# Reordered waits, layer-norm pieces and the first output-projection unit in a two-layer decoder step

**Trace summary.** The page is one execution under the profiler, slowest core; times in us unless marked ns, Lnnn a source line. Parts: engine busy times, 40 slices in busy tenths (PEclk is TensorE's granted clock), DMA queues, the critical chain, the costliest instruction groups (busy, mean ns, idle before and its releaser), DMA issues.

```text
span 2549.7 us, 48513 instructions
## 1 busy us (share of the span) xinstructions
PE 2466.5 (97%) x17827; PEld 2405.7 (94%) x17827; DVE 1412.4 (55%) x2496; ACT 952.3 (37%) x1840; POOL 1097.5 (43%) x748
## 2 busy tenths in 40 slices
PE   8999999999999999999999899999999999999997
PEld 8999998999999999989999688889899999999996
DVE  7555468333333766655356677762863333456656
ACT  5333145333333111343223677661543333321124
POOL 3543365444443222642233566654564444432233
PEclk9999999999999999999999899999999999999998
DMA  4223111222223223024588876651122222232221
GB/s 135 67 67 92 50 43 53 85 78 83 66 83 102 97 100 131 22 89 145 185 285 272 255 198 198 193 157 34 50 83 66 83 79 86 83 116 92 76 99 67
DMA packets 216685, 277.02 MB, mean 109 GB/s; under 512 B 14087, under 2 KB 169735, under 8 KB 215548
## 3 DMA queue, kind: packets, MB, share of 16 engines
q1 hardware_dynamic: 208412, 242.18, 29.9%
q0 software_dynamic: 8160, 33.30, 4.2%
HBM read 208.32 MB, written 67.15 MB: 108 GB/s over the span
## 4 chain that ended last, share of the span: by engine, by line
PE 80%; DMA 5%; DVE 5%; ACT 4%; issue 3%; POOL 2%; SPq 2%; POOLq 0%; DVEq 0%; ACTq 0%
PE ps L2855 25%; PE ps L2856 25%; PE ps L2857 25%; DMA o_t<-oe 2%; DMA ncb<-ccum 1%; PE ps L3365 1%; PE ps L3350 1%; PE ps L3347 1%; PE ps L3233 0%; PE ps L3383 0%; PE ps L3382 0%; SPq L770 0%; DMA qb<-q_new 0%; ACT xh L1462 0%; ACT x L1464 0%
## 5 line engine op out<-in xcount | busy, mean ns | idle before, releaser
L1064 POOL TENSOR_TENSOR pair_lo<-pair_raw,pair_hi 128x512 fp32r<-128x512 f32 x240 | 334.9, 1418 | 428.8 <-ACT pair_hi L1517 401.5
L2855 PE MATMUL ps<-th,pair_hi 128*128 128x258 f32 x1280 | 362.9, 283 | 4.7 <-DVE tl L2435 4.7
L2857 PE MATMUL ps<-th,pair_lo 128*128 128x258 f32 x1280 | 363.3, 284 | 0.0
L2856 PE MATMUL ps<-tl,pair_hi 128*128 128x258 f32 x1280 | 362.6, 283 | 0.0
L2855 PE MATMUL ps<-xh,pair_hi 128*128 128x258 f32 x1176 | 332.2, 282 | 3.5 <-DVE gates L2463 3.0
L2856 PE MATMUL ps<-xl,pair_hi 128*128 128x258 f32 x1176 | 332.2, 282 | 0.0
L935 POOL TENSOR_TENSOR wlo<-wraw,whi 128x1024 fp32r<-128x1024 f32 x68 | 171.9, 2530 | 363.3 <-ACT whi L1308 201.3
L2321 DVE TENSOR_TENSOR x<-x,ps 128x344 f32<-128x344 f32 x432 | 215.4, 511 | 158.6 <-PE ps L2857 157.9
L2855 PE MATMUL ps<-xh,whi 128*128 128x344 f32 x840 | 274.2, 326 | 8.5 <-ACT whi L1308 2.8
L2855 PE MATMUL ps<-zh,whi 128*128 128x344 f32 x864 | 280.2, 324 | 0.8 <-DVE opast L2789 0.3
L2856 PE MATMUL ps<-zl,whi 128*128 128x344 f32 x864 | 276.1, 320 | 0.0
(11 more groups left out here) (357 smaller groups left out, 6276.4 us busy)
## 6 DMA issues: line engine op xcount, KB each, us to landing
pair_raw<-ffn_w_gu SPq DMA_DIRECT2D x80, 512.0 KB, 4.9
zraw<-z_t SPq DMA_DIRECT2D x22, 1032.0 KB, 5.9
z_t<-zout SPq DMA_DIRECT2D x20, 1032.0 KB, 6.5
kp<-cache_k SPq DMA_DIRECT2D x32, 512.0 KB, 5.5
vp<-cache_v SPq DMA_DIRECT2D x32, 512.0 KB, 5.7
even_raw<-ffn_w_down SPq DMA_DIRECT2D x20, 512.0 KB, 4.0
wraw<-ffn_w_down SPq DMA_DIRECT2D x20, 512.0 KB, 4.7
pair_raw<-a_w_in SPq DMA_DIRECT2D x18, 512.0 KB, 5.1
```

Of the source, the lines that this page charges most:

```text
L1064: pool.tensor_tensor(pair_w[q]["lo"][k], pair_w[q]["raw"][k], f32(pair_hi[k][:, :]), ALU.subtract).then_inc(p["wlow"], 1)
L2855: pe.matmul(out, w_h, m_h, start=start, stop=False, skip_group_check=onto)
L2856: pe.matmul(out, w_h, m_l, start=False, stop=False, skip_group_check=onto)
L2857: return pe.matmul(out, w_l, m_h, start=False, stop=stop, skip_group_check=onto)
```

**Old kernel.**

| | before |
|---|---|
| time, median of 3 | 2551.64 us (2550.03 to 2554.41) |
| profiled execution, its time | 2551.64 us |
| profiled execution, its span | 2549.7 us |
| TensorE (PE) busy | 2466.5 us, 97% |
| VectorE (DVE) busy | 1412.4 us, 55% |
| ScalarE (ACT) busy | 952.3 us, 37% |
| GpSimd (POOL) busy | 1097.5 us, 43% |
| mean granted TensorE clock | 0.989 |
| chain that ended last | PE 80%, DMA 5%, DVE 5%, ACT 4% |

**Task.**

```
def _swiglu(x, w_gu, w_down):
    g, u = jnp.split(x @ w_gu, 2, axis=-1)
    return (jax.nn.silu(g) * u) @ w_down

def _short_conv(x, hist, w_in, conv_w, w_out):
    b_gate, c_gate, h = jnp.split(x @ w_in, 3, axis=-1)
    u = c_gate * h
    ext = jnp.concatenate([hist.astype(u.dtype), u], axis=1)
    z = conv_w[0] * ext[:, 0:T] + conv_w[1] * ext[:, 1:1 + T] + conv_w[2] * ext[:, 2:2 + T]
    return (b_gate * z) @ w_out, ext[:, -2:]

# trunk, DEPTH = 2, D = 1024, D_FF = 2816, 16 heads of 64
# layer 0: y = _short_conv(x);  layer 1: y = forgetting attention (one shared k, v, logf) @ b_w_o
# each layer:
#   x = _layer_norm(ALPHA * x + y, ln_g[l, 0], ln_b[l, 0])
#   x = _layer_norm(ALPHA * x + _swiglu(x, ffn_w_gu[l], ffn_w_down[l]), ln_g[l, 1], ln_b[l, 1])
# between the layers: k, v = split(x @ kv_w);  logf = log_sigmoid(x @ f_w + f_b);  cum = cumsum(logf)
# attention: softmax(q k^T / 8 + cum[t] - cum[s], s <= t) v,  q = x @ b_w_q
# run for x_prompt (1, 1024, 1024) and for x_sample (8, 1, 1024) with 512 cached rows each
```

**Change tried.** It moves orders and waits; the operations and their sizes stay the same.

- FFN entry: VectorE makes `t_sum(T_3)` after `t_low(T_2)` and `second_product(2)` instead of before them, the counts `UP_DONE` and `T_DONE` follow, two ScalarE waits go, and `fourth_hi` and `fourth_lo` lie in the area that `traw[T_3]` takes later.
- Projections: GpSimd adds the first row to the mean's sum before the low part of the weights, not after it; the variance of chunk 0 is issued three rows earlier.
- Triple of f, v and q: in the second chunk the f and v blocks come one after the other instead of row by row together; `first_q`, `first_q_low` and the hooks of the last variance and broadcast move.
- Last down projection: the second sum of squares, the spread and the centring are put in another order.
- First unit of the output projection (`first_o`): rows 0 to 6 for chunk 0, then for chunk 1, then for chunk 2, then row 7 for all three; before, rows were outermost, and one wait for the samples' sum goes.

```diff
--- before.py
+++ after.py
@@ -126,13 +126,13 @@
 M_N1K1, M_N1K2, M_S2, M_S1, M_S3, M_N2K2, M_S4 = range(MULTS)
 T_2, T_1, T_4, T_3 = range(4)
 
-UP_DONE = (1, 3, 8)
+UP_DONE = (1, 3, 7)
 REBUILT = 2
-T_DONE = {T_1: 4, T_2: 5, T_4: 6, T_3: 7}
+T_DONE = {T_1: 4, T_2: 5, T_4: 6, T_3: 8}
 UP_BANK = 7
 
 FOUR_ORDER = (((0,), (1,), (2,)), ((0,), (1,), (2,)), ((1,), (2,), (0,)))
-FIRST_ORDER = (((0,), (1,), (2,)), ((0, 1), (2,)), ((0, 1), (2,)))
+FIRST_ORDER = (((0,), (1,), (2,)), ((0,), (1,), (2,)), ((0, 1), (2,)))
 GATED = 8
 FORMED = 12
 PAIR_COUNTS = {"wsum": 4 * NP, "whigh": MULTS * NP, "wlow": MULTS * NP, "made": 2 * MULTS * NP, "saved": 6 * NP,
@@ -352,8 +352,8 @@
         traw = [Area(ZL_AT + 2 * i * ROW).put(f"traw{i}", [P, KH, HALF], F32) for i in range(4)]
         fourth = Area(ZH_AT + 2 * T_2 * ROW).put("fourth", [P, WCOLS], F32)
         zfirst = Area(ZH_AT + 2 * T_4 * ROW).put("zfirst", [P, 2, T], F32)
-        fourth_hi = Area(ZH_AT + 2 * T_1 * ROW).put("fourth_hi", [P, WCOLS], F32R)
-        fourth_lo = Area(ZH_AT + (2 * T_3 + 1) * ROW).put("fourth_lo", [P, WCOLS], F32R)
+        fourth_hi = Area(ZL_AT + 2 * T_3 * ROW).put("fourth_hi", [P, WCOLS], F32R)
+        fourth_lo = Area(ZL_AT + (2 * T_3 + 1) * ROW).put("fourth_lo", [P, WCOLS], F32R)
         silu = Area(ZH_AT + 2 * T_3 * ROW).put("silu", [P, NCH, CH], F32)
         zraw = [Area(ZL_AT + 2 * i * ROW).put(f"zraw{i}", [P, 2, T], F32) for i in range(2)]
         zraw.append(Area(XL_AT + 6 * ROW).put("zraw2", [P, 2, T], F32))
@@ -999,8 +999,8 @@
                 for m in range(CUT - 1):
                     low(n + m + WR, n + m + WR)
                     ln_sum(i, m + 1, whole(m + 1))
+                ln_sum(i, CUT, chunk(CUT, 0), 0)
                 low(n + CUT - 1 + WR, n + CUT - 1 + WR)
-                ln_sum(i, CUT, chunk(CUT, 0), 0)
                 for m in range(CUT + 1, KB):
                     ln_sum(i, m, chunk(m, 0), 0)
                 ln_squares_sum(i, 0)
@@ -1042,7 +1042,7 @@
                     ln_sum(i, m, chunk(m, 2), 2)
                     if i == 1 and m in (2, 3, 4, 5):
                         ln_low(i, 0, 2 * (m - 2), 2 * (m - 1))
-                    if m == 2:
+                    if m == (2 if i == 1 else 5):
                         ln_squares_sum(i, 1)
                 if i == 1:
                     low(nxt + 2, nxt + 2)
@@ -1549,7 +1549,6 @@
                         act.wait_ge(*p.at("tsum", T_DONE[T_3]))
                     save_m1(u)
                     if first:
-                        act.wait_ge(*p.at("tsum", UP_DONE[NCH - 1]))
                         t_high(T_3)
                         act.wait_ge(*p.at("zout", 32))
                         t_high(T_4)
@@ -1628,7 +1627,6 @@
                     pair_high(0, 0, 0, k)
                 first_gate(2)
                 second_gate(2)
-                act.wait_ge(*p.at("whole", NCH))
                 t_high(T_1)
                 for k in range(4, MULTS):
                     pair_high(0, 0, 0, k)
@@ -1696,9 +1694,9 @@
             ln_squares(1, 2, 3, 6)
             first_v(0)
             ln_out(1, 1, 3, 5)
-            first_q(0)
             ln_squares(1, 2, 6, 8)
             ln_out(1, 1, 5, 8)
+            first_q(0)
             ln_root(1, 2)
             first_v(1)
             ln_out(1, 2, 0, 5)
@@ -2400,18 +2398,15 @@
                     take(2, 4, 5)
                     odd(7)
                     take(2, 5, 6)
-                    if i == 1:
-                        ln_spread(i, 1, lambda: take(2, 6, 8))
-                    else:
-                        ln_spread(i, 1)
-                        take(2, 6, 8)
+                    ln_spread(i, 1, lambda: take(2, 6, 8))
                     ln_eps(i, 1)
                     if i == 1:
                         ln_rstd(i, 1)
                         ln_center(i, 2, 0, 3)
                     else:
+                        ln_center(i, 2, 0, 2)
                         ln_rstd(i, 1)
-                        ln_center(i, 2)
+                        ln_center(i, 2, 2, 8)
 
                 def first_product(c):
 
@@ -2528,9 +2523,9 @@
                 dve.wait_ge(*p.at("tsum", T_DONE[T_2]))
                 t_sum(T_4, x21, traw[T_2][:, :, :], ALU.subtract)
                 first_product(2)
-                t_sum(T_3, x22, x12, ALU.subtract)
                 t_low(T_2, 1)
                 second_product(2)
+                t_sum(T_3, x22, x12, ALU.subtract)
                 t_low(T_1, 2)
 
                 def first_next():
@@ -2576,8 +2571,6 @@
             ln_center(1, 2, 6, 8)
             ln_scale(1, 1, range(5, 6))
             ln_odd(1, 1, range(3, 4))
-            first_q_low(0)
-
             def last_rows():
 
                 ln_scale(1, 1, range(6, 7))
@@ -2587,6 +2580,7 @@
 
             ln_spread(1, 2, last_rows)
             ln_eps(1, 2)
+            first_q_low(0)
             ln_rstd(1, 2)
             first_f(1)
             ln_rows(1, 2)
@@ -2908,7 +2902,7 @@
 
             def ln_first_part(i):
 
-                return {(1, 0, 3): [lambda: ln_mean(i, 0)], (1, 2, 6): [lambda: ln_var(i, 0)],
+                return {(1, 0, 3): [lambda: ln_mean(i, 0)], (1, 2, 3): [lambda: ln_var(i, 0)],
                         (2, 0, 3): [lambda: ln_mean(i, 1)], (2, 0): [lambda: ln_bc(i, 0)]}
 
             def ln_second_part(i):
@@ -3224,7 +3218,7 @@
 
             triple(SLOTS["f"], UNITS["f"], xh, xl,
                    {(0, 0): [lambda: ln_var(1, 1)], (0, 1, 4): [lambda: ln_mean(1, 2)], (0, 1, 6): [lambda: ln_bc(1, 1)],
-                    (1, 1): [lambda: ln_var(1, 2)], (1, 2, 6): [lambda: ln_bc(1, 2)]},
+                    (1, 1, 4): [lambda: ln_var(1, 2)], (1, 2, 3): [lambda: ln_bc(1, 2)]},
                    ready_f, [(fhi, flo, H), (ehi[2], elo[2], P), (whi[:, 0, :], wlo[:, 0, :], P)], FIRST_ORDER)
 
             def transposes(src, bank, done):
@@ -3453,18 +3447,16 @@
                 s = n % WR
                 pe.wait_ge(w_hi, n + 1)
                 pe.wait_ge(w_lo, n + 1)
-                for c in range(NCH):
-                    pe.wait_ge(free[c], g)
-                for k in range(KB):
-                    pe.wait_ge(o_lo, o_count(k))
+                for last in range(2):
                     for c in range(NCH):
-                        if k == 0 and c == 1:
-                            pe.wait_ge(sm["osum"], KB + 1)
-                        rows = (k,) if c < NCH - 1 or k > 3 else range(4) if k == 3 else ()
-                        for r in rows:
-                            mm = passes(ps[:, c, 0:CH], whi[:, s, r * P:(r + 1) * P], wlo[:, s, r * P:(r + 1) * P],
-                                        sl(zh[:, r, :], c), sl(zl[:, r, :], c), r == 0, r == KB - 1)
-                        if k == KB - 1:
+                        if not last:
+                            pe.wait_ge(free[c], g)
+                        for k in range(KB - 1, KB) if last else range(KB - 1):
+                            if c == 0:
+                                pe.wait_ge(o_lo, o_count(k))
+                            mm = passes(ps[:, c, 0:CH], whi[:, s, k * P:(k + 1) * P], wlo[:, s, k * P:(k + 1) * P],
+                                        sl(zh[:, k, :], c), sl(zl[:, k, :], c), k == 0, k == KB - 1)
+                        if last:
                             mm.then_inc(full[c], 1)
 
             first_o(UNITS["o"])
```

**Effect.** Change in run time: +0.83%.

The kernel with the change takes 2573.14 us (median of four, 2570.49 to 2575.55) against 2551.47 us before: the medians differ by 21.7 us. The measured ratio is 1.0083, 95% interval 1.0069 to 1.0096. The profiled execution took 2574.82 us and spans 2572.8 us, 23.1 us more than the profiled one of before.

What follows compares the result with a forecast made beforehand. TensorE was taken as busy nearly all the time, so only its waits or lower clock move the end. The terms sum as 2551.6 + 5.3 + 1 + 0.5 = 2558.4; forecast 2558.0 us, range 2553.0 to 2561.5.

Steps and rivals of the forecast that it cites:

- The output projection's first unit: Attention's output projection, first unit: 5.3 us lost to blocks left after row 6 arrives, plus 1 us for the lower clock.
- The other moves find slack: Moves outside the four places named on TensorE's path, including those in the projections: no time added.
- The tail: Last normalization: VectorE gets small scale steps among the centrings, adding 0.5 us.
- The triple: Key/query triple: second chunk runs unshared, waits earlier for normalized rows and less afterwards; net zero.
- The FFN entries: Both FFN entries: the 2.35 us wait vanishes, but the stall shifts behind 2.9 us of products; net zero.
- The rival named: FFN entries and triple: shorter starvation avoids clock drops, giving back 5.8 us, ending at 2552.6 us; chance of same 0.27.

**Why the prediction was wrong.**

**Main cause.** The change puts work that was ready behind waits for work that was not, at four places on TensorE's path, and the granted clock falls behind several of the waits. Read from the traces, the first unit of the output projection lost 6.7 us, two small moves in the two projections 6.3 + 1.8 = 8.1 us, the tail 3.7 us and the triple of f, v and q 1.7 us: 20.2 us of the measured 21.7 us. Each moved part, alone or in a small group in the kernel before, delayed its own stretch as it did in the full change to within a microsecond; that is shown. The sizes in the second projection (1.8 us) and the triple (1.7 us) are rough, as these stretches vary by 1.1 and 1.5 us with unchanged code. The remaining 1.5 us are not assigned; attention, whose code is untouched, took from 294.9 to 310.7 us in the six kernels that hold part of the change.

**The direction was right, the size was not.** The prediction said 2558.0 us, range 2553.0 to 2561.5; 2573.1 us was measured. The step that failed is the sentence that gave the moves in the projections nothing, where the traces show 8.1 us; the terms for the tail (0.5 us against 3.7) and the triple (0 against 1.7) were too small as well.

**The output projection's first unit: right.** The prediction gave 5.3 us for the matmuls that are left over when the second to last row (row 6) arrives, and 1 us for the lower clock. The trace shows 6.7 us (12.5 us to 19.2 us up to chunk 0's sum), and with this part alone 6.1 us. With the starved stretch filled with throwaway blocks, the granted clock stayed at 1.00 instead of 0.50, and the sum came 7.9 us after row 6 was ready instead of 9.3 us: the clock's share is 1.4 us. The Trainium skill, in "TensorE: Matmul & The Clock Gate", section "HAM oscillation — how this bites in real kernels", describes a kernel whose matmuls wait for each tile's data and so start the next tile at the low clock. The two traces agree: starved, the unit ran at 0.50, and kept busy, at 1.00.

**"The other moves find slack": this step failed.** It was the sentence that covered both moves in the projections, and it hid 8.1 us.

- GpSimd's swap (the first row's sum for the mean before the last low weight part). In the second projection there is slack: with the swap alone ScalarE's high part was ready at 1771.40, GpSimd's sum had run beside it, and the low part began at 1771.62; the second projection took 0.2 us more. In the first projection GpSimd's sum needs a sum of VectorE, which has a residual step ahead of it; that step waits for a DMA until 329.79, so that VectorE's sum is made only at 331.67. GpSimd then starts the low part at 333.14 instead of 330.43, TensorE stands still for 2.78 us, and the clock is at 0.50 over the next 5 us. With the swap alone the first projection ended 4.6 us later. What holds in one of the two uses of a shared function did not hold in the other.
- The variance hook (the variance matmuls of chunk 0 issued three rows earlier). An instruction issued earlier is not executed earlier if its input is not ready: it started at 348.04 us against 348.19 us before. The matmuls issued behind it waited as well: 1.21 us, then a granted clock of 0.75 over 5 us. Alone, it cost 2.0 us in the first projection and 1.8 us in the second.

**The tail: sized at 0.5 us, measured 3.7 us.** The prediction looked at VectorE's small scale steps. GpSimd's sum of squares, moved behind three sums that come at TensorE's pace, weighed more: with it alone VectorE waited 2.61 us for it, and the tail grew by 2.9 us. With the squares as before and VectorE's new order kept, beside the new FFN entries and triple, the tail grew by 1.4 us.

**The triple: sized at zero, measured 1.7 us.** TensorE waited for the low rows 5.7 us in the full change, and 6.4 us in the kernel with the new triple but without the new projections, first unit and squares, against 4.6 us before. The waits moved forward, as predicted, but were not given back in full.

**The FFN entries: zero was right, the way there was not.** The prediction said that TensorE's wait would shift behind the next products, to the second low part. The trace shows it in front of them as before, 2.58 us against 2.35 us. The wait for the first low part is gone, but ScalarE's copy of the first product waits for the subtraction that now comes last (ready 1878.5), and TensorE waits for that copy. From the first weight difference to the down projection both kernels take 621.2 us in the first layer, and 621.8 and 622.2 us in the second.

**The rival named.** The way to no loss supposed that the clock drops at the FFN entries and in the triple would vanish. They did not: with the change the granted clock was still 0.71 over 4 us behind the second layer's FFN entry, and in the triple 0.50 over 4 us and 0.71 over the next 4, against 0.65 and 0.92 before.

**What to carry to other kernels.**

In a kernel whose busiest engine is at 97%, "this instruction has slack" has to be shown for each place where it runs: read, in every call of a shared function, when its input is ready and what is issued behind it on the same engine. Issuing a dependent instruction earlier than its input is ready makes nothing earlier and only holds what is issued behind it. When inputs arrive one by one, keep each arrival's whole use together, so that little is left when the last one lands.

**What the runs showed of the hardware.**

- A short wait on TensorE can cost more than itself. A 1.21 us wait was followed by a granted clock of 0.75 over 5 us, a 2.78 us wait by 0.50 over 5 us.
- Whether the clock falls differs between executions of the same code. Near 369 us it fell (0.57 over 4 us) in the trace of before and in one with the first projection unchanged, and not in the three others with the same code up to there, where `fourth_hi` came 1.0 to 1.4 us earlier. In the unchanged triple, with the same 4.6 to 4.7 us of waits for the low rows, it fell to 0.63 to 0.65 over 4 us in three traces, which took 85.5 to 85.9 us, and stayed at 1.00 in three, which took 84.4 to 85.0 us. The Trainium skill tells of such variation for the warm-up: the same kernel had 6, 11 or 14 matmuls at the low clock at its start ("TensorE: Matmul & The Clock Gate", section "What's actually happening"). No run here compares the start.
- The same VectorE residual step with two inputs in SBUF, 128x1032, took 3.35 us with GpSimd's low part (330.43 to 332.81) beside it before, and 1.24 us where GpSimd's low part had been moved behind it. Over all traces it took 3.31 to 3.43 us in the six with the old order and 1.24 us in the two with the new one. Timeline of the kernel before:

```profile
330.56 3.35 DVE L2154 SCALAR_TENSOR_TENSOR x<-xl,x 128x1032 f32<-128x1032 f32 x1
```

And with the swap alone:

```profile
330.52 1.24 DVE L2154 SCALAR_TENSOR_TENSOR x<-xl,x 128x1032 f32<-128x1032 f32 x1
```

The Trainium skill's "GPSIMD Engine Reference", section "1. Specifications", lists the SBUF interfaces as shared with VectorE, with contention for its instructions with two SBUF inputs; these rows agree. The faster step did not help here, as the low part behind it was what TensorE needed.
